# Output product of a decoder layer's mixing stage: tile pairs as seven block products, weight sums held in free expert slots

**Trace summary.** How to read it: one execution, slowest core, us unless ns; L and a number is a source line. 1 busy time by engine, 2 the same in 40 slices (tenths; PEclk the granted TensorE clock), 3 DMA queues, 4 the chain that set the end, 5 groups by cost and what they waited for, 6 DMA issues and landing times. The chain is left out here.

```text
span 1302.1 us, 17595 instructions
## 1 busy us (share of the span) xinstructions
PE 1232.4 (95%) x6060; PEld 819.7 (63%) x6060; DVE 612.3 (47%) x1224; ACT 434.0 (33%) x1029; POOL 301.1 (23%) x407
## 2 busy tenths in 40 slices
PE   7999999999998887999999999999988999999996
PEld 6887898888886555666655455566754544444432
DVE  4577445455445566766765222233558422222212
ACT  2122123122124444566655022333542222222211
POOL 3335314121032322211100000000103233333231
PEclk9999999999998998999999999999988999999998
DMA  9989998977936110311000920110149899999992
GB/s 337 320 312 351 315 361 307 334 266 267 309 130 203 39 43 25 139 40 57 9 10 9 355 105 1 65 65 33 71 175 384 331 354 404 395 382 368 382 369 101
DMA packets 99125, 277.54 MB, mean 213 GB/s; under 512 B 15328, under 2 KB 28896, under 8 KB 98912
## 3 DMA queue, kind: packets, MB, share of 16 engines
q1 hardware_dynamic: 86800, 250.14, 53.0%
q0 software_dynamic: 10368, 21.06, 4.3%
q10 hardware_dynamic: 1872, 5.25, 1.1%
HBM read 251.67 MB, written 41.55 MB: 225 GB/s over the span
## 5 line engine op out<-in xcount | busy, mean ns | idle before, releaser
L909 PE MATMUL asc<-arena,xa 128*128 128x256 f32 (+1 forms) x784 | 164.5, 366 | 0.2
L909 PE MATMUL asc<-arena 128*128 128x256 f32 (+1 forms) x728 | 155.9, 371 | 4.5 <-DVE raw L685 2.8
L909 PEld LDWEIGHTS asc<-arena,xa 128*128 128x128 f32 x784 | 139.4, 190 | 17.9 <-issue 1.4
L909 PEld LDWEIGHTS asc<-arena 128*128 128x128 f32 x728 | 131.0, 193 | 21.8 <-issue 3.1
L2540 PE MATMUL egu<-arena,kmT 128*128 128x512 f32 (+1 forms) x352 | 135.7, 604 | 3.3 <-DMA arena<-in_w_exp 2.7
L1677 DVE TENSOR_REDUCE anm<-asc 128x1 f32<-128x640 f32 (+7 forms) x128 | 90.1, 705 | 90.4 <-PE asc L1306 88.7
L1986 PE MATMUL xpj<-arena,xTA 128*128 128x512 f32 x256 | 111.4, 593 | 0.7 <-ACT xTA L2065 0.7
L1511 ACT ACTIVATE ap<-asc,anm 128x640 f32<-128x640 f32 (+7 forms) x128 | 89.5, 699 | 48.9 <-DVE anm L1677 47.8
L2540 PEld LDWEIGHTS egu<-arena,kmT 128*128 128x128 f32 (+1 forms) x352 | 51.6, 168 | 65.9 <-issue 65.0
L2674 DVE SCALAR_TENSOR_TENSOR vm<-egu,exg,vm 128x256 f32<-128x256 f32 x25 | 12.1, 484 | 158.2 <-ACT vm L2644 151.1
L1986 PEld LDWEIGHTS xpj<-arena,xTA 128*128 128x128 f32 x256 | 48.5, 190 | 58.8 <-issue 57.4
(11 more groups left out here) (472 smaller groups left out, 2175.6 us busy)
## 6 DMA issues: line engine op xcount, KB each, us to landing
arena<-in_w_exp SPq DMA_DIRECT2D x70, 1024.0 KB, 17.2
arena<-in_w_in SPq DMA_DIRECT2D x79, 512.0 KB, 5.9
arena<-sum_d SPq DMA_DIRECT2D x68, 512.0 KB, 5.1
wgu<-in_w_exp SPq DMA_DIRECT2D x20, 1024.0 KB, 20.2
sum_d<-arena SPq DMA_DIRECT2D x24, 512.0 KB, 6.6
wdn<-in_w_exp SPq DMA_DIRECT2D x6, 1024.0 KB
rope<-in_rope SPq DMA_DIRECT2D x16, 256.0 KB, 5.9
arena<-in_w_out SPq DMA_DIRECT2D x1, 4096.0 KB, 12.8
```

The source lines that it names most:

```text
L909: last = nc.tensor.matmul(region[to][:, 0:h], xa[p % 2][:, left, k, :], w[:, k, :], start=opens and k == 0, stop=k == 3, skip_group_check= ...
```

**Starting point.**

- median of 3 runs: 1306.81 us
- the profiled execution: 1304.11 us, span 1302.1 us
- TensorE: busy 1232.4 us, 6060 products and as many weight loads
- VectorE, ScalarE, GpSimd: busy 612.3, 434.0, 301.1 us
- output product A, all tiles: 256 records, 111.4 us summed, mean 593 ns

**Reference program.**

```python
x = x + mixed @ w_out                                   # A: output product, 1024x1024 @ 1024x1024
h = rms_norm(x, g_memx)
q = rms_norm((h @ mem_wq).reshape(B, S, 4, 64), q_norm) # B, C
p = softmax(q @ k.T); o = p @ v                         # C, D (k, v made earlier)
x = x + o @ mem_wo                                      # E
logits = rms_norm(x, g_ffn) @ w_router                  # F, then group top-1 and expert top-2
x = x + experts(x)
```

**Modification.** Tiles 2/3, 4/5 and 6/7 are taken as pairs. The turned inputs (A11 and A12: the two halves of the inner dimension of the first tile, A21, kept in the place named S3, and A22: those of the second) and the four quarters of `w_out` (b11 to b22) are combined by a scheme with seven block products of 4 multiplications 128x512 each: P1 to P7. Sums of the weights t1 to t4 and of the turned inputs S1 to S4 are made by GpSimd. The results are spread over the four quarters of the pair's residual by VectorE (one or two additions per product, P1 also a copy to `shared`) and by three additions of GpSimd (`spread_shared`). Tiles 0 and 1 stay as they were.

Steps 2, 4, 6 have the turns of both tiles and the products P1, P4, P6, P5; steps 3, 5, 7 have P3, P2, P7 as job "P". A new count `taken` replaces `x1` and `x2`: product number n over the two banks waits until product n - 2 has been added. h1 of the first tile of a pair is now made in the odd step between VectorE's additions of P2 and P7. The weight sums and the inputs lie in `arena` where slots 0 and 1 were loaded early; slots 0 to 2 are now loaded in step 8, behind the last output product, the gate and up part of slot 3 in step 10 and its down part in step 12. The core of the diff:

```diff
+OUTPUTS = {0: ("P1",), 1: ("P4", "P6", "P5"), 2: ("P3", "P2", "P7")}
+FACTORS = dict(P1=(A11, "b11"), P2=(A12, "b21"), P3=(S4, "b22"), P4=(A22, "t4"), P5=(S1, "t1"), P6=(S2, "t2"),
+               P7=(S3, "t3"))
+
+
+def mix_steps():
+
+    steps = []
+    for st in range(NT + AGE["F"]):
+        step = [(X, st - AGE[X]) for X in ORDER if X != "A" and 0 <= st - AGE[X] < NT]
+        if st < 2:
+            step.append(("A", st))
+        elif st < NT and st % 2 == 0:
+            step += [("A", st), ("A", st + 1)]
+        elif st < NT:
+            step.append(("P", st // 2))
+        steps.append(step)
+    return steps
+
+
+def dense_order(steps):
+
+    order = []
+    for step in steps:
+        for X, t in step:
+            if X == "E" or X == "A" and t < 2:
+                order += [(X, t, half) for half in range(2)]
+            elif X == "A":
+                order += [("A", t // 2, name) for name in OUTPUTS[t % 2]]
+            elif X == "P":
+                order += [("A", t, name) for name in OUTPUTS[2]]
+    return {job: k for k, job in enumerate(order)}
...
-        turned_to = {X: sb("xT" + X, [P, n, P]) for X, n in dict(A=8, B=8, C=2, D=8, E=2, F=8).items()}
+        turned_to = {X: sb("xT" + X, [P, n, P]) for X, n in dict(B=8, C=2, D=8, E=2, F=8).items()}
+        part = lambda at, n: m.arena[:, at:at + n].rearrange("p (k n) -> p k n", k=4)
+        weight = {f"b{r + 1}{c + 1}": m.w_out[:, 4 * r:4 * r + 4, 512 * c:512 * c + 512] for r in range(2) for c in range(2)}
+        weight.update({t: part(2048 * k, 2048) for k, t in enumerate(SUMS)})
+        xA = m.arena[:, 8192:8192 + 7 * 512].rearrange("p (i k q) -> p i k q", i=7, k=4)
+        plainA = [xA[:, 2 * t:2 * t + 2].rearrange("p i k q -> p (i k) q") for t in range(2)]
+        shared = m.arena[:, 8192 + 7 * 512:8192 + 8 * 512]
+        rows = lambda p, name: x1(2 * p + (name[1] == "2"))[:, 512 * (name[2] == "2"):512 * (name[2] == "2") + 512]
...
-                    if step == NT - 1:
+                    if step == NT - 3:
                         sp.wait_ge(s["o7out"], 16)
-                    if 1 < step < NT:
-                        load(step)
-                    if step in (2, 3):
-                        load_expert(sp, m, io, (step - 2) * EG, step - 2)
+                    if step < NT - 1 and step % 2:
+                        load(step + 1)
+                        load(step + 2)
+                    if step == NT:
+                        sp.wait_ge(s["mmA"], len(products))
+                        for slot in range(3):
+                            load_expert(sp, m, io, slot * EG, slot)
+                    if step == NT + AGE["B"]:
+                        sp.wait_ge(s["mmB"], NT)
+                        load_gateup(sp, m, io, 3 * EG, 3)
...
                     if step == NT - 1 + AGE["E"]:
-                        sp.wait_ge(s["mmA"], 2 * NT)
-                        load_expert(sp, m, io, 2 * EG, 2)
                         sp.wait_ge(s["mmE"], 2 * NT)
-                        load_expert(sp, m, io, 3 * EG, 3)
+                        load_down(sp, m, io, 3 * EG, 3)
...
+                def output(p, name):
+                    k = dense_at["A", p, name]
+                    left, right = FACTORS[name]
+                    pe.wait_ge(s["taken"], k - 1)
+                    if left in (A11, A12, A22):
+                        pe.wait_ge(s["evac"], use["A", 2 * p + (left == A22)] + (1 if left == A11 else 2))
+                    else:
+                        pe.wait_ge(s["xsum"], 4 * (p - 1) + {S1: 1, S2: 2, S3: 3, S4: 4}[left])
+                    if right in SUMS:
+                        pe.wait_ge(s["wsum"], {"t3": 1, "t1": 2, "t2": 3, "t4": 4}[right])
+                    for j in range(4):
+                        last = nc.tensor.matmul(pj[k % 2][:], xA[:, left, j, :], weight[right][:, j, :], start=j == 0, stop=j == 3)
+                    last.then_inc(s["mmA"], 1)
...
-                    if X in "AE":
-
-                        first, second = (t, max(0, t - AGE["E"] + 1)) if X == "A" else (min(NT, t + AGE["E"]), t)
+                    if X == "P" or X == "A" and t >= 2:
+                        for name in OUTPUTS[2 if X == "P" else t % 2]:
+                            output(t if X == "P" else t // 2, name)
+                    elif X in "AE":
                         w, kt = (m.w_out, KT) if X == "A" else (m.wo, 2)
                         if X == "E":
                             pe.wait_ge(m.wo_in, 16)
                         for half in range(2):
-                            if first:
-                                pe.wait_ge(s["x1"], 2 * first - 1 + half)
-                            if second:
-                                pe.wait_ge(s["x2"], 2 * second - 1 + half)
-                            dense(X, t, pj[half][:], lambda k: w[:, k, 512 * half:512 * half + 512], 512, kt)
+                            n = dense_at[X, t, half]
+                            if n >= 2:
+                                pe.wait_ge(s["taken"], n - 1)
+                            dense(X, t, pj[n % 2][:], lambda k: w[:, k, 512 * half:512 * half + 512], 512, kt)
...
-                    if 0 <= st - 1 < NT:
+                    if 0 <= st - 1 < NT and (st - 1 < 2 or (st - 1) % 2):
                         work("A", st - 1)
 
                 for st, step in enumerate(steps):
                     todo = dict(step)
+                    tiles = [t for X, t in step if X == "A"]
                     if st < AGE["B"]:
                         evac("A", st)
                         squares_A(st)
                             evac(X, todo[X])
                     if "E" in todo:
                         work("E", todo["E"])
-                    for X in "BA":
-                        if X in todo:
-                            evac(X, todo[X])
+                    if "B" in todo:
+                        evac("B", todo["B"])
+                    for t in tiles:
+                        evac("A", t)
                     if "E" not in todo:
                         squares_A(st)
                     for X in "CB":
                         if X in todo:
                             work(X, todo[X])
+                    if "P" in todo:
+                        work("A", 2 * todo["P"])
...
+                tt = nc.gpsimd.tensor_tensor
+                pool.wait_ge(m.w_out_in, 16)
+                for k, (to, first, second) in enumerate((("t3", "b22", "b12"), ("t1", "b12", "b11"), ("t2", "b22", "t1"),
+                                                         ("t4", "b21", "t2"))):
+                    if k >= 2:
+                        pool.wait_ge(s["wsum"], k)
+                    tt(weight[to], weight[first], weight[second], ALU.subtract).then_inc(s["wsum"], 1)
+
+                def root_of(X, t):
+                    ms, rs, a, b, n = dict(A=(s["msA"], s["rsA"], msA, rsA, 1), B=(s["msB"], s["rsB"], stq, pwq, 4),
+                                           E=(s["msE"], s["rsE"], msE, root(t), 1))[X]
+                    pool.wait_ge(ms, t + 1)
+                    tt(b if X == "E" else b[:], a[:], m.mhalf[:, 0:n], ALU.pow).then_inc(rs, 1)
+
+                def first_sums(p):
+                    pool.wait_ge(s["evac"], use["A", 2 * p + 1] + 2)
+                    tt(xA[:, S1], xA[:, S3], xA[:, A22], ALU.add).then_inc(s["xsum"], 1)
+                    pool.wait_ge(s["xsum"], 4 * (p - 1) + 1)
+                    tt(xA[:, S2], xA[:, S1], xA[:, A11], ALU.subtract).then_inc(s["xsum"], 1)
+
+                def last_sums(p):
+                    tt(xA[:, S3], xA[:, A11], xA[:, S3], ALU.subtract).then_inc(s["xsum"], 1)
+                    pool.wait_ge(s["xsum"], 4 * (p - 1) + 2)
+                    tt(xA[:, S4], xA[:, A12], xA[:, S2], ALU.subtract).then_inc(s["xsum"], 1)
+
+                def spread_shared(p):
+                    pool.wait_ge(s["taken"], dense_at["A", p, "P6"] + 1)
+                    for name in ("c12", "c22", "c21"):
+                        tt(rows(p, name), rows(p, name), shared, ALU.add).then_inc(s["spread"], 1)
+
                 for st, step in enumerate(steps):
-                    for X, t in sorted(step + [("A", st - 1)] * (0 <= st - 1 < NT), key=lambda job: "EABFDC".index(job[0])):
-                        if X in "BE" or X == "A" and t == st - 1:
-                            ms, rs, a, b, n = dict(A=(s["msA"], s["rsA"], msA, rsA, 1), B=(s["msB"], s["rsB"], stq, pwq, 4),
-                                                   E=(s["msE"], s["rsE"], msE, root(t), 1))[X]
-                            pool.wait_ge(ms, t + 1)
-                            nc.gpsimd.tensor_tensor(b if X == "E" else b[:], a[:], m.mhalf[:, 0:n], ALU.pow).then_inc(rs, 1)
+                    todo = dict(step)
+                    pair = st // 2 if st >= 2 and "A" in todo else None
+                    if "E" in todo:
+                        root_of("E", todo["E"])
+                    if 0 <= st - 1 < NT and (st - 1 < 2 or (st - 1) % 2):
```

(61 more changed lines are left out.)

56 lines of the change are left out of this document (34 added, 22 removed).

**Outcome.** Change in run time: +0.79%.

The changed kernel takes 1315.9 us (median of 4 runs, 1314.95 to 1319.56); the kernel before took 1306.27 in 4 runs (1305.36 to 1307.22). The ratio is 1.0079, 95% interval 1.0058 to 1.0100: slower by 9.6 us, 0.8%. Two later comparisons of the same two kernels gave 1.0091 (1.0075 to 1.0107) and 1.0076 (1.0051 to 1.0101).

What follows compares the result with a forecast made beforehand. The prediction took the mixing stage to be bound by TensorE's own work. Products -10.3, waits +19.7 and clock falls +6.0 gave +15.4 on the profiled 1304.11, so 1319.5, plus 2.7 to the median: 1322 us, range 1310 to 1328.

Steps and rivals of the forecast that it cites:

- The clock holds: Rival: TensorE's clock does not fall behind the new waits, so the 6.0 us are not lost; 1316.2 us, chance 0.06.
- Products: TensorE, mixing stage: 28 multiplications per pair instead of 32, three pairs, saving 12 x 0.858 = 10.3 us.
- Place of the waits: TensorE idles for VectorE between P4 and P6 in steps 2, 4, 6, and below 1 us ahead of P7 in step 7.
- Length of the waits: Waits of 1.4, 5.2, 3.7, 0.5 us, lengthened by GpSimd's sums going ahead of VectorE to 19.7 us together.
- The order on ScalarE: Mixing stage: a second evacuation ahead delays the square in steps 2 and 4, and the exponentials in step 6 (query 3.4 later).
- The clock: TensorE's clock falls to 0.50 behind the waits of steps 2, 4 and 6; three falls of 2.0, 6.0 us.
- Weight sums: GpSimd, start of mixing: four sums take 20.3 us without delaying h1 of tile 0; cover 4.5 us, at worst 1.7 lost.
- Loads: Expert loads moved to step 8 cost nothing and do not remove TensorE's one load wait of 2.7 us in the expert stage.
- VectorE first at each conflict: Rival: VectorE goes ahead of GpSimd's sums, waits total 10.8 us, two clock falls; 1311.3 us, chance 0.16.
- Neither: Rival: neither conflicts with GpSimd's sums nor clock falls occur; +0.5 us, 1307.3, no difference, chance 0.06.
- other side: Rival: VectorE reaches P1 within 7.75 us of B's end in every even step, keeping the 10.3 us; 1296.5, chance 0.07.
- early loads: Rival: the early loads remove the experts' load wait of 2.7 us and perhaps a 1.7 us fall; 1317.8, chance 0.06.

Runs made afterwards that it cites:

- e4_fill: Changed kernel plus 9, 15 and 12 idle 128x256 multiplications ahead of P6 in steps 2, 4 and 6; 1318.94 us, ratio 1.0098 to before.
- e2_seven: Kernel before, with the last eighth of the inner dimension left out of the output product of tiles 2 to 7; 1367.58 us, ratio 1.0461.
- e7_both: Changed kernel with VectorE taking P1 ahead of the query norm and ScalarE squaring x1 between the two evacuations; 1297.86 us, ratio 0.9926 to before.
- e6_act: Changed kernel with ScalarE squaring x1 between the two evacuations in steps 2 and 4, not behind both; 1306.61 us, ratio 1.0002 to before.
- e5_dve: Changed kernel with VectorE handling P1 ahead of the query norm, P4 and P3 behind it, then the router's choice; 1301.26 us, ratio 0.9955 to before.
- e9_twice: e7_both with each of the four weight sums made twice on GpSimd; 1312.03 us, ratio 1.0029 to before.
- e1_loads: Kernel before with only the expert loads of slots 0 to 3 moved as in the change; 1306.84 us, ratio 0.9999 to before.
- e3_yield: Changed kernel with GpSimd's first sums waiting for h1 and its last sums for the scaled query; 1317.23 us, ratio 1.0075 to before.
- e8_tail: e7_both plus 6 idle multiplications in the 2.90 us wait and 1 ahead of the last E turn; 1294.04 us, ratio 0.9900 to before.

**Why the prediction was right, and where it missed.**

Direction and mechanism held: forecast 1322, range 1310 to 1328, measured 1315.9. The whole time alone could not have said so: 1315.9 lies nearer to the rival "The clock holds" (1316.2) than to the forecast, and it is the trace and e4_fill that put this rival out. By its steps:

- **Products.** -10.3 us. Measured alone in e2_seven (-10.3 to the cut) and through e7_both (-10.05).
- **Place of the waits.** Between P4 and P6 of steps 2, 4 and 6, and ahead of P7 of step 7, put down to VectorE, and nowhere else: as forecast.
- **Length of the waits.** Forecast 5.2, 7.7, 6.3, 0.5, together 19.7; measured 4.17, 6.92, 5.75, 0.32, together 17.2. Counted from start to start, with the tail of a record, they are 17.8. What missed is mainly the size of the conflicts. Forecast 1.27 each; in step 2 h1, the square and the scaling lost 0.93, 1.05 and 1.05 (3.0, forecast 3.8), in step 4 h1 and the scaling 0.95 and 1.06 (2.0, forecast 2.5), in step 6 the square 0.41, the scaling 1.06 and the first step of the choice 0.8 (2.3, forecast 2.6). Together 7.3 where 8.9 was said. A sum of 1.26 us does not cost its full length. h1 and the scaling would have started 0.06 to 0.14 us behind the sum's start in any case, and they end sooner behind the sum's end (1.09 and 0.28) than they last alone (1.28 and 0.42). Who comes first was right: GpSimd, at each place where the forecast counts a conflict.
- **The order on ScalarE.** In step 4 the square was forecast 1.67 behind the end of B, where before it began 2.66 ahead of it. In after it starts at 801.86, B of the step having ended at 800.20: 1.66 behind it. e6_act takes this cause away: 4.17 and 6.92 become 0.64 and 1.77. Step 6, forecast as the exponentials' case, did not react; there B ended at 863.38, and ScalarE reads the query out 3.46 behind that, forecast 3.6. ScalarE's timeline of after, steps 4 and 6:

```profile
801.86 1.06 ACT L2151 ACTIVATE xjunk<-x 128x1024 bf16<-128x1024 f32 x1
...
866.84 0.41 ACT L2157 ACTIVATE xqraw<-xqb 128x256 f32<-128x256 f32 x1
```

- **The order on VectorE.** P1 handled last. e5_dve takes it away, and the waits become 3.0 in all.
- **The clock.** Forecast three falls of 2.0, 6.0 us. Measured 8.83, 9.08 and 8.80 for 7.03: 1.8, 2.05, 1.77, together 5.6. e4_fill removes them, and to the cut the stage falls by 5.3. "The clock holds" is out. The estimate made from the Trainium skill, TensorE: Matmul & The Clock Gate, section "HAM oscillation" (2.5 us for three), is under half of what the trace has.
- **Weight sums.** Forecast 20.3 us, cover 4.5; measured:

```profile
719.08 18.96 POOL L2207 TENSOR_TENSOR arena<-arena 128x2048 f32<-128x2048 f32 x4
```

  (GpSimd's timeline of after.) h1 of the first tile is made at 738.64, its turn starts at 746.27. With 1.28 for h1 and 0.1 for the signal the cover is 6.3, as e9_twice confirmed by 6.4. Not foreseen: these sums hold the two operations with which VectorE ends the work of the stage ahead. VectorE's timeline of after:

```profile
719.15 4.99 DVE L2364 TENSOR_TENSOR arena<-arena,lastpw 128x512 f32<-128x512 f32 x1 [1.75 <-POOL lastpw L2200]
724.17 4.89 DVE L2365 TENSOR_TENSOR arena<-arena 128x512 f32<-128x512 f32 x1
728.98 0.67 DVE L2257 TENSOR_TENSOR first<-first,xpj 128x512 f32<-128x512 f32 x1
```

  They took 0.69 each before. It cost nothing: from the start of the stage to the turn of the first tile's query input it is 30.34 us (746.27 - 715.93), before 30.40 (748.98 - 718.58). That it costs nothing is no merit of the prediction, which says nothing of this place.
- **Loads.** As forecast nothing: e1_loads, and the wait of 2.8 for 2.7.
- **Sum.** -10.3 + 17.8 + 5.6 = +13.1 by the measured terms; the stage grew by 13.2. Forecast +15.4, so the two terms that missed, the waits by 1.9 and the clock by 0.4, missed on the same side. Of the 6.1 us between 1322 and 1315.9, 2.2 are this. The stages ahead were 2.65 shorter in the profiled execution of after than in that of before, the rest 0.6 longer. The remainder is rounding and the distance from profiled execution to median, 2.7 before and 0.95 after. The forecast's step that takes the profiled execution of before as the base has an error of some us that no row of one profile shows. By the whole times the change costs 9.6, 11.7 and 11.8 us in the three comparisons, by the stage 13.2.

The rivals: "VectorE first at each conflict" had 1311.3 and is out by the rows of after, where GpSimd came first. e3_yield, which makes VectorE first at h1 and the scaling, did not reach its waits (13.8, not 10.8): in step 2 the sums then delay the power in GpSimd's own queue, and in step 6 the wait hardly moved. "Neither", "other side" and "early loads" are out by the waits, by e5_dve and e6_act, and by e1_loads. The other side was reachable, though: it needed P1 handled within 7.75 us of B's end, and e7_both does that.

**What to carry to other kernels.**

When a product is split into parts that alternate between two banks, the first part must be emptied within the time of the second: look at what stands ahead of that on the emptying engine and on the engine that feeds it before counting what the split saves (here two reorderings of a few lines turned 10 to 12 us lost into 9 won). Sums of two SBUF operands on GpSimd belong where VectorE reads PSUM or is idle, and a wait added to make them yield delays whatever else is in GpSimd's queue. Compare the part of the program between two fixed points of the trace where you can: it repeated within 0.5 us where whole executions differ by several.

**What was unexpected of the hardware.**

- The same instructions ahead of the mixing stage took 715.93 to 724.55 us in 14 profiled executions; the mixing stage of an unchanged kernel repeated within 0.5.
- Of the waits ahead of P6, that of 2.81 us in e3_yield had no fall of the clock behind it (P6 and P5 7.13), those of 4.17 to 6.92 had one each, which cost 1.8 to 2.9 (9.95 in e3_yield behind 4.93, 9.84 in e6_act behind 5.75). The same wait of 5.75 cost 1.8 in after and 2.8 in e6_act. The wait of 2.90 for `xTE` cost 1.7 in before and after, and nothing in e3_yield and e6_act. From the timeline of e6_act, where the earlier trace rows had 5.29:

```profile
947.87 0.66 PE L2038 MATMUL xtp<-early,x 128*128 128x128 f32 x4 [2.90 <-ACT xTE L2144]
948.36 3.60 PE L2046 MATMUL xpj<-arena,xTE 128*128 128x512 f32 x8
```

- In the last steps, where TensorE has turns and a router product of 36 columns, the clock fell behind waits of 0.5 and 0.9 us in some kernels, and not in others with the same code there. In e8_tail (stretches of 1 us, as above):

```profile
954.00:955.00 1.00, 0.12 (x2) 1.00 0.00 0
955.00:956.00 1.00, 1.00 (x7) 0.54 1.04 421
```

  Loads begin at the same time (DMA share 0 to 1.04), but they alone do not make the difference: in e1_loads they begin beside the same product, and the clock stays.

```profile
969.00:970.00 1.00, 1.00 (x11) 1.00 1.01 409
```

  What else decides it these runs do not tell.
